# Gated expert sums on TensorE in the last stage of a hybrid decoder layer, with five residual tiles kept on chip

## The chip, the core and the metric

The kernel runs on one core of one Trainium2 chip. The metric is the device time of one launch in microseconds (us). The core has TensorE (PE, with its weight loads PEld), VectorE (DVE), ScalarE (ACT), GpSimd (POOL) and SyncE (SP); each works through its own queue in order and waits on semaphores for the others.

## The reference, cut to what matters

One layer: a mixer (a recurrent group and an attention group) with a residual, then a mixture of experts (two experts for each token), a residual, and a final norm. The change touches how the last two lines below are computed, on 2048 prompt tokens and 8 sample tokens of width 1024, all in float32:

```python
experts, gates = hier_route(hf, w_rg, w_re)          # two experts and two gates per token
yb = lax.map(run, (xb, blk_expert))                  # expert outputs, sorted by expert
contrib = yb[slot] * gates                           # gated
x = x + zeros.at[tok_sorted].add(contrib)            # residual + gate0*y0 + gate1*y1
y = x * rsqrt(mean(x * x) + eps) * norm_final_g      # final RMSNorm
```

## The kernel before

Tokens go in tiles of 128 (one token a partition): 16 prompt tiles, n = 0 to 15, and tile 16 with the 8 sample tokens. The program has five stages, one after the other, each with its own queues for the engines: projections and recurrence; prompt attention; output projection and routing (`project_out_and_route`); experts; and the last stage, `combine`. All order is written out by hand with semaphores.

The routing stage makes `xr = x + o_ps`, the residual row of a token, from the PSUM result of the output projection (L1719: two 128x512 adds a tile on VectorE), and stores it to the DRAM scratch `res`; two buffers `xr` take turns, and SP waits for a store before it loads the next input into the same buffer (`load_input`, L1326; `store`, L1333). Prompt attention has gathered copies of keys and queries in `kc` and `qc` (L975, L978).

The last stage, for each tile n:

- SP loads the residual rows from `res` into `acc` (6 buffers, L2273), and stores the finished tile (L2281).
- POOL gathers the two expert outputs of every token with two indirect DMAs into `part` (6 buffers of two, L2306).
- VectorE does `add(n, 0)` and `add(n, 1)` (L2334), each `acc = part * gate + acc` over 128x1024; then, of the tile before, `take_mean(n-1)` between the two adds (L2342) and `normalise(n-1)` behind them: a reciprocal (L2347), four one-column steps that refine it (L99 to L105) and `acc * rstd * gain` (L2355).
- ScalarE squares and sums `acc` of tile n (L2319) and takes the square root of the mean (L2323).

The order on VectorE is this loop:

```python
for n in range(TILES + 1):
    add(n, 0)
    if n:
        take_mean(n - 1)
    add(n, 1)
    if n:
        normalise(n - 1)
```

So the trip of a tile's mean to ScalarE and back (L2342, L2323, L2347) lies beside `add(n, 1)` of the next tile. TensorE has no work in this stage.

Of the kernel before, what the change touches and what calls it, by code (L numbers as in the profile page):

```python
# [7 lines left out]
F32 = mybir.dt.float32  # L8
# [8 lines left out]
P = 128  # L17
# [21 lines left out]
SLOT_BLOCKS = OUT_BLOCKS + 2  # L39
ROWS = SEQ + P  # L40


# [814 lines left out]
def prompt_attention(nc, A, S, O, R, W):  # L857
# [16 lines left out]
    with ExitStack() as ctx:  # L874
# [6 lines left out]
        blank = sb("blank", [CAP, D])  # L881
        kc = sb("kc", [P, 2, PAIRS, 4 * P])
        qc = sb("qc", [P, 2, PAIRS, P])
        masks = sb("masks", [P, 2 * P])
# [309 lines left out]
def project_out_and_route(nc, A, S, O, R, W):  # L1194

    with ExitStack() as ctx:
# [7 lines left out]
        catT = [sb(f"catT{i}", [P, KT, P]) for i in range(2)]  # L1204
        xr = [sb(f"xr{i}", [P, D]) for i in range(2)]
        parts = sb("parts4", [P, 2, 3 * ATH, ROW])
# [98 lines left out]
        def window(cache, d):  # L1305

            return cache[0].rearrange("b w h e -> b w (h e)")[:, WIN - P * d:WIN, :]\
                .rearrange("b (j r) e -> j b r e", r=d)[:, :, 0, :]

        @block.sync  # L1310
        def _(sp):
            def load_parts(n):
                u = n % 2
                sp.dma_start(parts[:, u].rearrange("p (k h) e -> p k (h e)", k=3),
                             S["att"][:, n * P:n * P + P, :].rearrange("k t e -> t k e")).then_inc(parts_in[u], 16)

            def load_cat(n):
                u = n % 2
                if n >= 2:
                    sp.wait_ge(o_done, 2 * n - 2)  # L1320
                if n < LAST:
                    sp.dma_start(catT[u][:, 0:HGH, :], S["catT"][:, :, n * P:n * P + P].rearrange("c p t -> p c t")).then_inc(cat_in[u], 16)

            def load_input(n):
                u = n % 2
                if n >= 2:  # L1326
                    sp.wait_ge(res_stored[u], 16 * (n // 2))
                if n == LAST:
                    sp.dma_start(xr[u][0:NS, :], A["x_sample"][:, 0, :]).then_inc(x_in[u], 16)
                else:  # L1330
                    sp.dma_start(xr[u][:], A["x_prompt"][0, n * P:n * P + P, :]).then_inc(x_in[u], 16)

            def store(n):  # L1333
                u = n % 2
                sp.wait_ge(x1_ready, 2 * n + 2)
                sp.wait_ge(h2_ready, n + 1)
                sp.dma_start(S["res"][n * P:n * P + P, :], xr[u][:]).then_inc(res_stored[u], 16)
                sp.dma_start(S["hrows"][n * P:n * P + P, :], h2[:, u, :]).then_inc(h_stored[u], 16)

            load_cat(0)  # L1340
            load_parts(0)
            load_parts(1)
            load_input(0)
            load_cat(1)
            load_input(1)
            for n in range(NT):
                if n + 2 < TILES:
                    sp.wait_ge(att_ready, n + 1)
                    load_parts(n + 2)
                if n >= 1:  # L1350
                    if n + 1 < NT:
                        load_cat(n + 1)
                    store(n - 1)
                    if n + 1 < NT:
                        load_input(n + 1)
                if n == 13:
                    sp.wait_ge(pv_done, 2)
                    sp.wait_ge(state_stored, 16)
                    load_expert(sp, A, "w_expert_gate", W["gate"][:, 0], 0, weights_in)
                    load_expert(sp, A, "w_expert_up", W["up"][:, 0], 0, weights_in)  # L1360
                if n == 14:
                    load_expert(sp, A, "w_expert_gate", W["gate"][:, 1], 1, weights_in)
                    load_expert(sp, A, "w_expert_up", W["up"][:, 1], 1, weights_in)
            store(LAST)
            sp.wait_ge(weights_in, 64)
            for u in range(2):
                sp.wait_ge(res_stored[u], 16 * (TILES // 2 + 1 - u))
                sp.wait_ge(h_stored[u], 16 * (TILES // 2 + 1 - u))
# [167 lines left out]
        def _(act):  # L1536
# [13 lines left out]
            for n in range(NT):  # L1550
# [4 lines left out]
                if n:  # L1555
                    act.wait_ge(rstd_ready, n)
                nc.scalar.activation(junk[:], xr[u][:], ACT.Square, accum_out=square_sum[:]).then_inc(squared, 1)
                act.wait_ge(mean_ready, n + 1)
# [4 lines left out]
                if n >= 2:  # L1563
                    act.wait_ge(h_stored[u], 16 * (n // 2))
                nc.scalar.activation(h2[:, u, :].rearrange("p (t q) -> p t q", t=KT), xr[u][:].rearrange("p (q t) -> p t q", t=KT),
                                     ACT.Copy, scale=rstd[:]).then_inc(h2_ready, 1)
# [25 lines left out]
        def _(dve):  # L1592
# [121 lines left out]
            def add_input(n, half):  # L1714
# [3 lines left out]
                c = slice(half * 512, half * 512 + 512)  # L1718
                nc.vector.tensor_tensor(xr[u][:, c], o_ps[half][:], xr[u][:, c], ALU.add).then_inc(x1_ready, 1)  # L1719

# [523 lines left out]


def combine(nc, A, S, R):

    with ExitStack() as ctx:
        sb = lambda n, s, d=F32: ctx.enter_context(nc.sbuf_tensor(n, s, d))
        sem = semaphores(nc, ctx)  # L2250
        gain = sb("final_gain", [P, D])
        part = [[sb(f"part{u}{k}", [P, D]) for k in range(2)] for u in range(DEEP)]
        acc = sb("acc7", [P, DEEP, D])
        junk = sb("junk7", [P, D], BF16)
        square_sum, mean, root, guess, tmp, rstd = (sb(n, [P, 2]) for n in ("ssq7", "mean7", "root7", "guess7", "tmp7", "rstd7"))
        still, carrier = sb("still7", [1, 1]), sb("carrier7", [1, 1])
        gain_in, still_ready, carried = sem("gain_in"), sem("still_ready7"), sem("carried7")
        res_in, out_stored = ([sem(f"{n}{u}") for u in range(DEEP)] for n in ("res_in7", "out_stored7"))
        parts_in = [[sem(f"part_in{u}{k}") for k in range(2)] for u in range(DEEP)]
        added, summed, squared, mean_ready, rooted, guessed, steps, rstd_ready, out_ready = (  # L2260
            sem(n + "7") for n in ("added", "summed", "squared", "mean_ready", "rooted", "guessed", "steps",
                                   "rstd_ready", "out_ready"))
        block = ctx.enter_context(nc.Block())
        size = lambda n: NS if n == TILES else P
        turn = lambda n: n // DEEP

        @block.sync
        def _(sp):
            def load(n):
                u, m = n % DEEP, size(n)  # L2270
                if n >= DEEP:
                    sp.wait_ge(out_stored[u], 16 * turn(n))
                sp.dma_start(acc[0:m, u, :], S["res"][n * P:n * P + m, :]).then_inc(res_in[u], 16)  # L2273

            def store(n):
                u = n % DEEP
                sp.wait_ge(out_ready, n + 1)
                if n == TILES:
                    sp.dma_start(A["y_sample"], acc[0:NS, u, :]).then_inc(out_stored[u], 16)
                else:  # L2280
                    sp.dma_start(A["y_prompt"][n * P:(n + 1) * P, :], acc[:, u, :]).then_inc(out_stored[u], 16)  # L2281

# [13 lines left out]
        def _(pool):  # L2296
            pool.wait_ge(still_ready, 1)
            for n in range(TILES + 1):
# [6 lines left out]
                for k in range(2):  # L2305
                    pool.indirect_dma_start(out=part[u][k][0:m, :], out_offset=None, in_=S["y_slots"],  # L2306
                                            in_offset=bass.IndirectOffsetOnAxis(ap=R["slots"][0:m, k, n:n + 1], axis=0))\
                        .then_inc(parts_in[u][k], 16)

        @block.scalar  # L2310
        def _(act):
            for n in range(TILES + 1):
                u, m, c = n % DEEP, size(n), slice(n % 2, n % 2 + 1)
# [3 lines left out]
                if n:  # L2317
                    act.wait_ge(squared, n)
                nc.scalar.activation(junk[0:m, :], acc[0:m, u, :], ACT.Square, accum_out=square_sum[0:m, c]).then_inc(squared, 1)  # L2319
                act.wait_ge(mean_ready, n + 1)  # L2320
                if n >= 2:
                    act.wait_ge(guessed, n - 1)
                nc.scalar.activation(root[0:m, c], mean[0:m, c], ACT.Sqrt).then_inc(rooted, 1)  # L2323

        @block.vector
        def _(dve):
            def add(n, k):
                u, m = n % DEEP, size(n)
                if k == 0:
                    dve.wait_ge(res_in[u], 16 * turn(n) + 16)  # L2330
                else:
                    dve.wait_ge(added, n + 1)
                dve.wait_ge(parts_in[u][k], 16 * turn(n) + 16)  # L2333
                nc.vector.scalar_tensor_tensor(acc[0:m, u, :], part[u][k][0:m, :], R["gates"][0:m, n, k:k + 1],  # L2334
                                               acc[0:m, u, :], ALU.mult, ALU.add).then_inc(added if k == 0 else summed, 1)

# [7 lines left out]
            def normalise(n):  # L2344
# [8 lines left out]
                if n == 0:  # L2353
                    dve.wait_ge(gain_in, 16)
                nc.vector.scalar_tensor_tensor(acc[0:m, u, :], acc[0:m, u, :], rstd[0:m, c], gain[0:m, :],  # L2355
                                               ALU.mult, ALU.mult).then_inc(out_ready, 1)

            nc.vector.memset(still[:], 0.0).then_inc(still_ready, 1)  # L2358
            for n in range(TILES + 1):
                add(n, 0)  # L2360
                if n:
                    take_mean(n - 1)
                add(n, 1)
                if n:
                    normalise(n - 1)
# [10 lines left out]
def build(nc, A, S):  # L2376
    project_and_hgrn(nc, A, S)
    with ExitStack() as ctx:
# [4 lines left out]
             "token_of": sb("token_of", [CAP, SLOT_BLOCKS], I32), "ident": sb("ident", [P, P], F32),  # L2383
             "ffn_gain": sb("ffn_gain", [P, KT], F32)}
        with ExitStack() as of_experts:
# [49 lines left out]
```

## Time and profile before

| | us |
|---|---|
| three runs | 2958.31, 2950.52, 2956.31; median 2956.31 |
| profiled execution, its own time | 2961.93 |
| its span | 2960.1 |
| last stage: first instruction on VectorE to end of the last normalise | 2863.75 to 2956.74 |
| PE / DVE / ACT / POOL busy over the span | 93% / 67% / 28% / 13% |

The shares of busy time are means over five stages with different limits: PE is busy 93% of the span and not at all in the last 100 us, where VectorE and the DMA queues work. What the change is worth is read in the last stage and, for the rows kept on chip, in the routing stage (about 1346 to 1728 us).

### The profile page before, as it was taken

The page shows a single profiled execution, that of the slowest core. Times are in us where ns is not written, and L with a number is a line of the kernel's source. Part 1 is how long each engine was busy: PE and PEld are TensorE (multiplying, and loading weights), DVE is VectorE, ACT ScalarE, POOL GpSimd, SP SyncE. Part 2 cuts the span into 40 slices and gives each one's busy share as a digit, 9 for nine tenths or more (in the row PEclk, how much of TensorE's full clock was granted, in tenths as well). Part 3 has the DMA queues.
Part 4 walks back from the last instruction along what each step waited for, and adds up shares of the span by engine and source line. Part 5 has one row for each costly group of instructions (what it writes and reads, how often), then busy time and mean ns, then how long its engine had stood idle before and what let it go on. Part 6 is the DMA issues. An engine that isn't in the chain of part 4 may idle for free. (4 is left out here: it accounts for less than half of the span.)

```text
span 2960.1 us, 47840 instructions
## 1 busy us (share of the span) xinstructions
PE 2747.5 (93%) x17665; PEld 1470.8 (50%) x17665; DVE 1978.6 (67%) x4067; ACT 834.9 (28%) x1765; POOL 393.6 (13%) x532
## 2 busy tenths in 40 slices
PE   8999999999999899997899959999999999999950
PEld 4555555555555488884455424444444444444420
DVE  5777677766777566665987467566566566656649
ACT  2222222222222255562543212222222222222122
POOL 1121111211112004341000000000000000000025
PEclk9999999999999899898999979999999999999975
DMA  8322332223322266547564449999999999999968
GB/s 307 133 82 82 113 120 93 81 81 117 118 91 81 83 187 201 159 140 234 175 219 172 189 157 409 411 407 417 411 408 412 415 411 411 412 411 409 407 238 350
DMA packets 192263, 722.00 MB, mean 244 GB/s; under 512 B 63008, under 2 KB 99888, under 8 KB 166576
## 3 DMA queue, kind: packets, MB, share of 16 engines
q1 hardware_dynamic: 161152, 610.19, 53.7%
q0 software_dynamic: 23568, 85.34, 8.4%
q10 hardware_dynamic: 7456, 25.37, 2.3%
q8 instruction: 47, 0.77, 0.1%
q14 instruction: 40, 0.33, 0.0%
HBM read 616.48 MB, written 171.47 MB: 266 GB/s over the span
## 5 line engine op out<-in xcount | busy, mean ns | idle before, releaser
L386 PE MATMUL z_ps<-w_in,xT 128*128 128x512 f32 x1792 | 790.0, 594 | 2.3 <-DMA w_in<-in_w_in_dram 2.3
L386 PEld LDWEIGHTS z_ps<-w_in,xT 128*128 128x128 f32 x1792 | 333.5, 191 | 379.0 <-issue 379.0
L2049 PE MATMUL a_ps<-w_gate,xT 128*64 128x512 f32 x1024 | 456.0, 598 | 3.4 <-DVE hidden L2149 2.8
L2049 PE MATMUL a_ps<-w_up,xT 128*64 128x512 f32 x1024 | 456.1, 599 | 0.0
L2133 DVE COPY hiddenT<-h_ps 128x384 f32<-128x384 f32 x64 | 35.7, 558 | 375.5 <-PE h_ps L2067 375.5
L2049 PEld LDWEIGHTS a_ps<-w_gate,xT 128*64 128x64 f32 x1024 | 135.7, 137 | 286.9 <-issue 285.9
L1409 PE MATMUL o_ps<-w_out,catT 128*128 128x512 f32 x544 | 249.8, 614 | 13.5 <-DMA catT<-scratch_catT 6.7
L2077 PE MATMUL ya_ps<-w_down,hiddenT 128*64 128x512 f32 x1024 | 235.4, 602 | 1.3 <-ACT y L2006 1.3
L2058 PE MATMUL b_ps<-w_up,xT 128*32 128x256 f32 x2048 | 233.4, 381 | 0.0
L2058 PE MATMUL b_ps<-w_gate,xT 128*32 128x256 f32 x2048 | 233.4, 380 | 0.0
L2145 DVE RECIPROCAL sig_a<-sig_a 64x512 f32<-64x512 f32 x64 | 214.1, 3345 | 2.2
L1070 ACT ACTIVATE probs<-probs,att_rows 128x256 f32<-128x256 f32 (+1 forms) x384 | 143.6, 449 | 119.7 <-DVE att_rows L1104 119.7
L1104 DVE CUSTOM_DVE_ANT_0 probs<-s_ps,masks 128x256 f32<-128x256 f32 (+1 forms) x384 | 115.9, 362 | 89.6 <-PE s_ps L1009 74.2
L1409 PEld LDWEIGHTS o_ps<-w_out,catT 128*128 128x128 f32 x544 | 104.9, 198 | 136.3 <-issue 123.3
L2003 ACT ACTIVATE y<-ya_ps 64x512 f32<-64x512 f32 x128 | 75.8, 592 | 328.8 <-PE yb_ps L2081 327.2
L1045 PE MATMUL ao_ps<-v,probsT 128*128 128x65 f32 x1200 | 155.6, 285 | 4.0 <-DVE probsT L1113 4.0
L1045 PEld LDWEIGHTS ao_ps<-v,probsT 128*128 128x128 f32 x1200 | 145.1, 198 | 25.6 <-issue 22.1
L2058 PEld LDWEIGHTS b_ps<-w_gate,xT 128*32 128x32 f32 x2048 | 114.1, 110 | 84.0
L1984 POOL TENSOR_TENSOR carrier<-still 1x1 f32<-1x1 f32 x66 | 12.1, 183 | 999.8 <-DVE index L2118 999.2
L2077 PEld LDWEIGHTS ya_ps<-w_down,hiddenT 128*64 128x64 f32 x1024 | 68.2, 137 | 138.1 <-issue 136.7
L2049 PEld LDWEIGHTS a_ps<-w_up,xT 128*64 128x64 f32 x1024 | 135.8, 137 | 0.0
L701 DVE TENSOR_REDUCE attn<-masked 128x128 f32<-128x1024 f32 x64 | 122.8, 1919 | 4.6
(370 smaller groups left out, 4120.4 us busy)
## 6 DMA issues: line engine op xcount, KB each, us to landing
w_gate<-in_w_expert_gate_dram SPq DMA_DIRECT2D x64, 2048.0 KB, 9.0
w_up<-in_w_expert_up_dram SPq DMA_DIRECT2D x64, 2048.0 KB, 15.0
w_down<-in_w_expert_down_dram SPq DMA_DIRECT2D x64, 2048.0 KB, 15.9
scratch_y_slots<-y ACTq DMA_DIRECT2D x64, 384.0 KB, 10.5
scratch_y_slots<-blank POOLq DMA_DIRECT2D x6, 2688.0 KB, 15.0
w_in<-in_w_in_dram SPq DMA_DIRECT2D x7, 2048.0 KB, 17.9
scratch_att<-att_rows SPq DMA_DIRECT2D x48, 264.0 KB, 2.2
parts<-scratch_att SPq DMA_DIRECT2D x16, 792.0 KB, 5.6
```

The costliest lines, as they stand in the source:

```text
L386: last = nc.tensor.matmul(z_ps[(u + g) % 2][:], xT[:, u, t, :], w_in[:, t, Z_COLUMN[g]:Z_COLUMN[g] + 512], start=(t == 0), stop=(t == KT - 1))
L701: nc.vector.reduce_sum(attn[:, h % 2, :], masked[:].rearrange("p l t -> p t l"), axis=AX.X)\
L1045: last = nc.tensor.matmul(out, probsT[:, g % 2, a, at:at + P], v1[:, x % V_SLOTS, h, :], start=(j == 0), stop=(j == len(tiles) - 1))
L1070: last = nc.scalar.activation(probs[:, g % 2, a, at], probs[:, g % 2, a, at], ACT.Exp, scale=-1.0, bias=rows[:, k % ROWS_HELD, h, ROW - 1: ...
L1104: last = nc.vector.tensor_tensor_reduce(probs[:, g % 2, a, at], s_ps[g % 2][a][:, at], masks[:, 2 * P - n:], 1.0, FAR, ALU.add, ALU.min, r ...
L1409: last = nc.tensor.matmul(o_ps[half][:], catT[n % 2][:, c, :], w_out[:, c, half * 512:half * 512 + 512], start=(c == 0), stop=(c == KT - 1))
L2003: nc.scalar.activation(y[0:WIDE, u, k * 512:k * 512 + 512], ya_ps[k * WIDE:(k + 1) * WIDE, :], ACT.Copy)\
L2049: last = nc.tensor.matmul(a_ps[k * WIDE:(k + 1) * WIDE, :], xT[:, u, c, 0:WIDE], w[:, u, c, :], start=(c == 0), stop=(c == KT - 1))
L2058: last = nc.tensor.matmul(b_ps[k * REST:(k + 1) * REST, :], xT[:, u, c, WIDE:CAP], w[:, u, c, k % 2 * Q:k % 2 * Q + Q], start=(c == 0), st ...
L2077: nc.tensor.matmul(ya_ps[k * WIDE:(k + 1) * WIDE, :], hiddenT[:, c, 0:WIDE], w_down[:, u, c, k * 512:k * 512 + 512], start=(c == 0), stop= ...
L2133: nc.vector.tensor_copy(hiddenT[:], h_ps[:]).then_inc(hiddenT_ready, 1)
L2145: nc.vector.reciprocal(sig_a[:], sig_a[:]).then_inc(sig_a_steps, 1)
```

## The change

1. A tile `held` of five times 128x1024 lives through all stages from prompt attention on. In the routing stage, tiles 11 to 15 get their input loaded into it and their residual row formed in it; these five are neither stored to `res` nor loaded from it. `kc` and `qc` of prompt attention become views of its memory.
2. In the last stage ScalarE makes, for each tile and each of the two experts, a 128x128 matrix with the gates on its diagonal (`weigh`: identity times gate, L2357 of the new kernel). TensorE multiplies it with the gathered rows: four 128x512 matmuls a tile, two of each half in one PSUM bank, so that the bank holds gate0*y0 + gate1*y1 (L2345). Two pairs of banks and two pairs of matrices take turns.
3. VectorE adds the two PSUM halves to the residual row (L2385: two 128x512 adds in place of two 128x1024 multiply-adds), and `take_mean(n-1)` and `normalise(n-1)` both follow `add(n)`.

```diff
+        xr = [R["held"][:, n - TILES + HELD, :] if is_held(n) else two_rows[n % 2][:] for n in range(NT)]
...
             def load_input(n):
                 u = n % 2
-                if n >= 2:
-                    sp.wait_ge(res_stored[u], 16 * (n // 2))
+                if not is_held(n) and n >= 2:
+                    sp.wait_ge(res_stored[u], 16 * stores_of(u, n))
...
-                sp.dma_start(S["res"][n * P:n * P + P, :], xr[u][:]).then_inc(res_stored[u], 16)
+                if not is_held(n):
+                    sp.dma_start(S["res"][n * P:n * P + P, :], xr[n]).then_inc(res_stored[u], 16)
...
+def is_held(n):
+
+    return TILES - HELD <= n < TILES
...
+        @block.tensor
+        def _(pe):
+            for n in range(TILES + 1):
+                u, m, v = n % DEEP, size(n), n % 2
+                pe.wait_ge(weights_ready, 2 * n + 2)
+                for k in range(2):
+                    pe.wait_ge(parts_in[u][k], 16 * turn(n) + 16)
+                    if k == 0 and n >= 2:
+                        pe.wait_ge(summed, n - 1)
+                    for half in range(2):
+                        last = nc.tensor.matmul(o_ps[v][half][0:m, :], weight[0:m, v, k, 0:m],
+                                                part[u][k][0:m, half * 512:half * 512 + 512], start=(k == 0), stop=(k == 1))
+                last.then_inc(mixed, 1)
...
+            def weigh(n):
+
+                v = n % 2
+                if n >= 2:
+                    act.wait_ge(mixed, n - 1)
+                for k in range(2):
+                    nc.scalar.activation(weight[:, v, k, :], ident[:], ACT.Copy, scale=R["gates"][:, n, k:k + 1]).then_inc(weights_ready, 1)
+
+            weigh(0)
+            weigh(1)
...
                 nc.scalar.activation(root[0:m, c], mean[0:m, c], ACT.Sqrt).then_inc(rooted, 1)
+                if n + 2 <= TILES:
+                    weigh(n + 2)
...
-            def add(n, k):
+            def add(n):
                 u, m = n % DEEP, size(n)
-                if k == 0:
-                    dve.wait_ge(res_in[u], 16 * turn(n) + 16)
-                else:
-                    dve.wait_ge(added, n + 1)
-                dve.wait_ge(parts_in[u][k], 16 * turn(n) + 16)
-                nc.vector.scalar_tensor_tensor(acc[0:m, u, :], part[u][k][0:m, :], R["gates"][0:m, n, k:k + 1],
-                                               acc[0:m, u, :], ALU.mult, ALU.add).then_inc(added if k == 0 else summed, 1)
+                if not is_held(n):
+                    dve.wait_ge(res_in[u], 16 * loads_of(u, n))
+                dve.wait_ge(mixed, n + 1)
+                for half in range(2):
+                    of = rows(n)[:, half * 512:half * 512 + 512]
+                    last = nc.vector.tensor_tensor(of, o_ps[n % 2][half][0:m, :], of, ALU.add)
+                last.then_inc(summed, 1)
...
             for n in range(TILES + 1):
-                add(n, 0)
+                add(n)
                 if n:
                     take_mean(n - 1)
-                add(n, 1)
-                if n:
                     normalise(n - 1)
```

On ScalarE the last stage reads, before, for tiles 0 to 2 (`junk` is the square, `root` the square root):

```order
L2319 ACTIVATE junk,ssq<-acc 128x1024
L2323 ACT_TABLE_LOAD
L2323 ACTIVATE root<-mean 128x1
L2319 ACTIVATE junk,ssq<-acc 128x1024
L2323 ACTIVATE root<-mean 128x1
```

and in the changed kernel, from the same place (`weight` is the gate matrix; the first four are those of tiles 0 and 1, the next two those of tile 2):

```order
L2357 ACTIVATE weight<-ident,gates 128x128 x4
L2368 ACTIVATE junk,ssq<-acc 128x1024
L2372 ACT_TABLE_LOAD
L2372 ACTIVATE root<-mean 128x1
L2357 ACTIVATE weight<-ident,gates 128x128 x2
L2368 ACTIVATE junk,ssq<-acc 128x1024
L2372 ACTIVATE root<-mean 128x1
L2357 ACTIVATE weight<-ident,gates 128x128 x2
```

The matrices of tile n+2 stand behind the root of tile n.

On VectorE one turn of the loop reads, before (`guess` to `rstd` are the steps of the reciprocal root of the tile before):

```order
L2334 SCALAR_TENSOR_TENSOR acc<-part,gates,acc 128x1024
L2342 TENSOR_SCALAR mean<-ssq 128x1
L2334 SCALAR_TENSOR_TENSOR acc<-part,gates,acc 128x1024
L2347 RECIPROCAL guess<-root 128x1
L99 TENSOR_TENSOR tmp<-guess 128x1
L101 TENSOR_TENSOR tmp<-tmp,mean 128x1
L103 TENSOR_SCALAR tmp<-tmp 128x1
L105 TENSOR_TENSOR rstd<-guess,tmp 128x1
L2355 SCALAR_TENSOR_TENSOR acc<-acc,rstd,final_gain 128x1024
```

and in the changed kernel, of a tile whose rows are held:

```order
L2385 TENSOR_TENSOR held<-o_ps,held 128x512 x2
L2393 TENSOR_SCALAR mean<-ssq 128x1
L2398 RECIPROCAL guess<-root 128x1
L100 TENSOR_TENSOR tmp<-guess 128x1
L102 TENSOR_TENSOR tmp<-tmp,mean 128x1
L104 TENSOR_SCALAR tmp<-tmp 128x1
L106 TENSOR_TENSOR rstd<-guess,tmp 128x1
L2406 SCALAR_TENSOR_TENSOR held<-held,rstd,final_gain 128x1024
```

The add that stood between the mean and the reciprocal is gone, and both of the tile before now stand behind the add of this tile.

## Rows read from the trace of the kernel before

**Rows 1.** Window, DMA summary and a wait (us, times, longest) of the last stage

```profile
2900.00:2905.00 5.00, 0.00 (x0) 0.00 (x0) 4.83 (x10) 1.35 (x3) 4.52 (x4) 0.50 1.02 419
DMA packets 9459, 34.24 MB, mean 353 GB/s; under 512 B 1104, under 2 KB 1104, under 8 KB 9456
DVE acc L2334 <- DMA part<-scratch_y_slots,slots: 12.8, 4, 9.3
```

**Rows 2.** Timeline: start, us, engine, line; VectorE through one tile

```profile
2902.68 1.28 DVE L2334 SCALAR_TENSOR_TENSOR acc<-part,gates,acc 128x1024 f32<-128x1024 f32 x1
2903.88 0.15 DVE L2342 TENSOR_SCALAR mean<-ssq 128x1 f32<-128x1 f32 x1
...
2905.20 0.16 DVE L2347 RECIPROCAL guess<-root 128x1 f32<-128x1 f32 x1
2906.16 1.29 DVE L2355 SCALAR_TENSOR_TENSOR acc<-acc,rstd,final_gain 128x1024 f32<-128x1024 f32 x1
2907.36 1.28 DVE L2334 SCALAR_TENSOR_TENSOR acc<-part,gates,acc 128x1024 f32<-128x1024 f32 x1
```

**Rows 3.** Timeline: the second add of tile 1 and what it waited for

```profile
2880.58 1.28 DVE L2334 SCALAR_TENSOR_TENSOR acc<-part,gates,acc 128x1024 f32<-128x1024 f32 x1 [1.13 <-DMA part<-scratch_y_slots,slots]
```

**Rows 4.** Timeline: mean, root and normalise of the last tile

```profile
2954.16 0.13 DVE L2342 TENSOR_SCALAR mean<-ssq 8x1 f32<-8x1 f32 x1
2954.33 0.20 ACT L2323 ACTIVATE root<-mean 8x1 f32<-8x1 f32 x1 [1.06 <-DVE mean L2342]
2954.57 0.15 DVE L2347 RECIPROCAL guess<-root 8x1 f32<-8x1 f32 x1 [0.27 <-ACT root L2323]
2955.47 1.27 DVE L2355 SCALAR_TENSOR_TENSOR acc<-acc,rstd,final_gain 8x1024 f32<-8x1024 f32 x1
```

**Rows 5.** Groups and timeline: operations of the added kinds in the routing stage

```profile
L1719 DVE TENSOR_TENSOR xr<-o_ps,xr 128x512 f32<-128x512 f32 x34 | 23.4, 687 | 50.1 <-PE o_ps L1409 50.1
1693.75 1.28 DVE L1674 TENSOR_TENSOR h2T<-t_ps,ffn_gain 128x512 f32<-128x512 f32 x2
L1573 ACT ACTIVATE w_up<-w_up,s_cols 128x128 f32<-128x128 f32 x32 | 9.5, 402 | 0.0
1406.54 9.46 ACT L1573 ACTIVATE w_up<-w_up,s_cols 128x128 f32<-128x128 f32 x32
```

**Rows 6.** Line L1409, output projection: matmuls after a pause and in full run

```profile
1683.38 0.50 PEld L1409 LDWEIGHTS o_ps<-w_out,catT 128*128 128x128 f32 x2 [6.03 <-DVE catT L1795]
L1409 PE MATMUL o_ps<-w_out,catT x3: 1061/1061/1061, 1685.2 to 1687.0; 128*128 128x512 f32 x3
1686.10 0.34 PEld L1409 LDWEIGHTS o_ps<-w_out,catT 128*128 128x128 f32 x1 [0.52 <-issue]
1693.86 0.30 PEld L1409 LDWEIGHTS o_ps<-w_out,catT 128*128 128x128 f32 x2
1695.26 0.19 PEld L1409 LDWEIGHTS o_ps<-w_out,catT 128*128 128x128 f32 x1 [0.24 <-issue]
L1409 PE MATMUL o_ps<-w_out,catT x544: 592/593/1224, 1349.8 to 1700.4; 128*128 128x512 f32 x182
```

**Rows 7.** Windows: TensorE's busy time and granted clock around pauses

```profile
1712.00:1716.00 4.00, 3.05 (x15) 3.08 (x15) 1.77 (x8) 0.00 (x0) 0.00 (x0) 0.50 0.32 123
1716.00:1720.00 4.00, 0.93 (x5) 0.54 (x4) 2.96 (x20) 0.60 (x3) 0.00 (x0) 0.50 0.00 0
2849.00:2850.00 1.00, 0.70 (x2) 0.30 (x4) 0.00 (x0) 0.25 (x1) 0.00 (x0) 0.51 0.00 0
2853.00:2854.00 1.00, 1.00 (x8) 0.28 (x4) 0.00 (x0) 0.00 (x0) 0.00 (x0) 1.00 0.00 0
2856.00:2857.00 1.00, 0.35 (x8) 0.00 (x0) 0.00 (x0) 0.49 (x1) 0.00 (x0) 1.00 0.00 0
2858.00:2859.00 1.00, 0.00 (x0) 0.00 (x0) 0.00 (x0) 0.93 (x4) 0.00 (x0) 1.00 0.00 0
```

**Rows 8.** Waits of the SP queue in the routing stage

```profile
SPq L1331 <- DMA scratch_res<-xr: 50.7, 14, 7.9
```

More of the change, by code:

```diff
@@ L40 @@
 ROWS = SEQ + P
+HELD = 5
 ZF, ZQ, ZV, ZK, ZA, ZW, ZG = range(7)
@@ L881, in prompt_attention @@
         blank = sb("blank", [CAP, D])
-        kc = sb("kc", [P, 2, PAIRS, 4 * P])
-        qc = sb("qc", [P, 2, PAIRS, P])
+        spare = R["held"][:].rearrange("p n d -> p (n d)")
+        kc = spare[:, 0:8 * PAIRS * P].rearrange("p (u c t) -> p u c t", u=2, c=PAIRS)
+        qc = spare[:, 8 * PAIRS * P:10 * PAIRS * P].rearrange("p (u c t) -> p u c t", u=2, c=PAIRS)
         masks = sb("masks", [P, 2 * P])
@@ L1204, in project_out_and_route @@
         catT = [sb(f"catT{i}", [P, KT, P]) for i in range(2)]
-        xr = [sb(f"xr{i}", [P, D]) for i in range(2)]
+        two_rows = [sb(f"xr{i}", [P, D]) for i in range(2)]
+        xr = [R["held"][:, n - TILES + HELD, :] if is_held(n) else two_rows[n % 2][:] for n in range(NT)]
         parts = sb("parts4", [P, 2, 3 * ATH, ROW])
@@ L1308, in window, with stores_of @@
                 .rearrange("b (j r) e -> j b r e", r=d)[:, :, 0, :]
+        def stores_of(u, n):
+            return len([m for m in range(u, n, 2) if not is_held(m)])
         @block.sync
@@ L1325, in load_input @@
                 u = n % 2
-                if n >= 2:
-                    sp.wait_ge(res_stored[u], 16 * (n // 2))
+                if not is_held(n) and n >= 2:
+                    sp.wait_ge(res_stored[u], 16 * stores_of(u, n))
                 if n == LAST:
-                    sp.dma_start(xr[u][0:NS, :], A["x_sample"][:, 0, :]).then_inc(x_in[u], 16)
+                    sp.dma_start(xr[n][0:NS, :], A["x_sample"][:, 0, :]).then_inc(x_in[u], 16)
                 else:
-                    sp.dma_start(xr[u][:], A["x_prompt"][0, n * P:n * P + P, :]).then_inc(x_in[u], 16)
+                    sp.dma_start(xr[n], A["x_prompt"][0, n * P:n * P + P, :]).then_inc(x_in[u], 16)
             def store(n):
@@ L1366, in _ @@
             for u in range(2):
-                sp.wait_ge(res_stored[u], 16 * (TILES // 2 + 1 - u))
+                sp.wait_ge(res_stored[u], 16 * stores_of(u, NT))
                 sp.wait_ge(h_stored[u], 16 * (TILES // 2 + 1 - u))
@@ L1556, in _ @@
                     act.wait_ge(rstd_ready, n)
-                nc.scalar.activation(junk[:], xr[u][:], ACT.Square, accum_out=square_sum[:]).then_inc(squared, 1)
+                nc.scalar.activation(junk[:], xr[n], ACT.Square, accum_out=square_sum[:]).then_inc(squared, 1)
                 act.wait_ge(mean_ready, n + 1)
@@ L1564, in _ @@
                     act.wait_ge(h_stored[u], 16 * (n // 2))
-                nc.scalar.activation(h2[:, u, :].rearrange("p (t q) -> p t q", t=KT), xr[u][:].rearrange("p (q t) -> p t q", t=KT),
+                nc.scalar.activation(h2[:, u, :].rearrange("p (t q) -> p t q", t=KT), xr[n].rearrange("p (q t) -> p t q", t=KT),
                                      ACT.Copy, scale=rstd[:]).then_inc(h2_ready, 1)
@@ L1718, in add_input @@
                 c = slice(half * 512, half * 512 + 512)
-                nc.vector.tensor_tensor(xr[u][:, c], o_ps[half][:], xr[u][:, c], ALU.add).then_inc(x1_ready, 1)
+                nc.vector.tensor_tensor(xr[n][:, c], o_ps[half][:], xr[n][:, c], ALU.add).then_inc(x1_ready, 1)
             def sample_piece(n):
@@ L2249, in combine @@
         sb = lambda n, s, d=F32: ctx.enter_context(nc.sbuf_tensor(n, s, d))
+        nc_psum = lambda n: ctx.enter_context(nc.psum_tensor(n, [P, 512], F32))
         sem = semaphores(nc, ctx)
@@ L2255, in combine @@
         square_sum, mean, root, guess, tmp, rstd = (sb(n, [P, 2]) for n in ("ssq7", "mean7", "root7", "guess7", "tmp7", "rstd7"))
+        ident = R["ident"]
+        weight = sb("weight7", [P, 2, 2, P])
+        o_ps = [[nc_psum(f"o_ps7{v}{half}") for half in range(2)] for v in range(2)]
+        weights_ready, mixed = sem("weights_ready7"), sem("mixed7")
         still, carrier = sb("still7", [1, 1]), sb("carrier7", [1, 1])
@@ L2259, in combine @@
         parts_in = [[sem(f"part_in{u}{k}") for k in range(2)] for u in range(DEEP)]
-        added, summed, squared, mean_ready, rooted, guessed, steps, rstd_ready, out_ready = (
-            sem(n + "7") for n in ("added", "summed", "squared", "mean_ready", "rooted", "guessed", "steps",
+        summed, squared, mean_ready, rooted, guessed, steps, rstd_ready, out_ready = (
+            sem(n + "7") for n in ("summed", "squared", "mean_ready", "rooted", "guessed", "steps",
                                    "rstd_ready", "out_ready"))
@@ L2265, in combine, with rows @@
         turn = lambda n: n // DEEP
+        loads_of = lambda u, n: len([m for m in range(u, n + 1, DEEP) if not is_held(m)])
+        def rows(n):
+            return R["held"][:, n - TILES + HELD, :] if is_held(n) else acc[0:size(n), n % DEEP, :]
         @block.sync
@@ L2270, in load @@
                 u, m = n % DEEP, size(n)
+                if is_held(n):
+                    return
                 if n >= DEEP:
                     sp.wait_ge(out_stored[u], 16 * turn(n))
-                sp.dma_start(acc[0:m, u, :], S["res"][n * P:n * P + m, :]).then_inc(res_in[u], 16)
+                sp.dma_start(rows(n), S["res"][n * P:n * P + m, :]).then_inc(res_in[u], 16)
             def store(n):
@@ L2278, in store @@
                 if n == TILES:
-                    sp.dma_start(A["y_sample"], acc[0:NS, u, :]).then_inc(out_stored[u], 16)
+                    sp.dma_start(A["y_sample"], rows(n)).then_inc(out_stored[u], 16)
                 else:
-                    sp.dma_start(A["y_prompt"][n * P:(n + 1) * P, :], acc[:, u, :]).then_inc(out_stored[u], 16)
+                    sp.dma_start(A["y_prompt"][n * P:(n + 1) * P, :], rows(n)).then_inc(out_stored[u], 16)
             for n in range(2):
@@ L2318, in _ @@
                     act.wait_ge(squared, n)
-                nc.scalar.activation(junk[0:m, :], acc[0:m, u, :], ACT.Square, accum_out=square_sum[0:m, c]).then_inc(squared, 1)
+                nc.scalar.activation(junk[0:m, :], rows(n), ACT.Square, accum_out=square_sum[0:m, c]).then_inc(squared, 1)
                 act.wait_ge(mean_ready, n + 1)
@@ L2354, in normalise @@
                     dve.wait_ge(gain_in, 16)
-                nc.vector.scalar_tensor_tensor(acc[0:m, u, :], acc[0:m, u, :], rstd[0:m, c], gain[0:m, :],
+                nc.vector.scalar_tensor_tensor(rows(n), rows(n), rstd[0:m, c], gain[0:m, :],
                                                ALU.mult, ALU.mult).then_inc(out_ready, 1)
@@ L2383, in build @@
              "token_of": sb("token_of", [CAP, SLOT_BLOCKS], I32), "ident": sb("ident", [P, P], F32),
-             "ffn_gain": sb("ffn_gain", [P, KT], F32)}
+             "ffn_gain": sb("ffn_gain", [P, KT], F32), "held": sb("held", [P, HELD, D], F32)}
         with ExitStack() as of_experts:
```

## The prediction, written before the changed kernel ran

> **What bounds the kernel now.** I read the windows first, then the chain of waits that ended last, then the timeline of one tile, and last the waits of SP and the windows with TensorE's clock. In a window of the last stage (columns: busy time of PE, PEld, DVE, ACT, POOL; granted clock; DMA share; GB/s) VectorE is busy 4.83 of 5 us, TensorE has nothing to do and stands at the lower of its two levels, 0.50 or 1.2 GHz, and the DMA engines are full at 419 GB/s [rows 1]. The chain of waits runs through VectorE from the first gathered rows to the end, so there the stage is VectorE's. One tile takes 2907.36 - 2902.68 = 4.68 us: a gated add that starts 1.20 us before the mean behind it, 1.32 from the mean to the reciprocal with the second gated add between, 0.96 to the normalise and 1.20 to the next tile [rows 2]. ScalarE's root costs nothing, since the second add lies beside it. The reader should also see what is absent: the adds wait for gathered rows four times in the whole stage, 12.8 us, 9.3 of it before the first one [rows 1], and by the timeline these are the four adds of tiles 0 and 1; after that the DMA engines are full and nobody waits for them, because rows are fetched six tiles ahead.
>
> **What goes, tile by tile.** Two multiply-adds of 1.28 go; two 128x512 adds from PSUM come. The routing stage has the same add, 0.687 us each, and a pair of that size takes 1.28 [rows 5]; it lets the next instruction start about 1.20 behind its start, as an add of 1.28 does in rows 2. So VectorE saves about 1.3 us of adds. It pays something back: mean and reciprocal now stand side by side, and nothing lies beside the trip to ScalarE. On the last tile, where nothing does so today either, mean to reciprocal takes 2954.57 - 2954.16 = 0.41 [rows 4]. VectorE alone would need 1.20 + 0.41 + 0.90 (reciprocal to normalise) + 1.20 = 3.71 a tile, 0.97 less than now.
>
> **What comes in a row.** But VectorE is no longer alone. The order says: the matrices of tile n+1 stand on ScalarE behind the root of tile n-1; that root waits for the mean of n-1; that mean stands on VectorE behind the add of n. So from one add to the next everything below is in sequence, though there are two pairs of matrices and banks, and TensorE can't work ahead. From the start of add(n):
> - pair of adds to the mean: 1.20 (by the pattern of the adds before) [rows 2, 5];
> - mean to the end of the root: 0.17 + 0.20 = 0.37 [rows 4], so 1.57;
> - two matrices: 32 such 128x128 scalings by a column take 9.46 us, one 0.40, so a step of (9.46 - 0.40) / 31 = 0.29, and one starts 0.11 before the one ahead ends [rows 5]. 1.57 - 0.11 + 0.29 + 0.40 = 2.15;
> - a wake-up of TensorE: 0.1 (mean to root and root to reciprocal show 0.04 [rows 4]; I take more, since PE's times are modelled), so 2.25;
> - four matmuls of 128x128 by 128x512. L1409 is that same shape. After a pause they run from the first weight load at 1683.38 to the fourth start at 1686.10 and its 1.061: 3.78 us. In full run it is 1693.86 to 1695.26 and 0.593: 1.99 us [rows 6]. These are the two bounds of this term;
> - wake-up of VectorE: 0.1.
>
> The period from one add to the next is so 2.25 + 3.78 + 0.1 = 6.1 us at the low level and 2.25 + 1.99 + 0.1 = 4.3 at the full one, against 4.68 now. VectorE's own 3.71 lies inside both.
>
> The Trainium skill (FP8 and Floating Point Precision, section TensorE Precision Notes) speaks against this change more than the trace does: it counts four passes through the array for true FP32. By that rule, as an estimate, 512 columns would take 4 x 512 / 2.4 GHz = 0.85 us at the full level and 1.7 at the low one, and the period at the low level would be near 9.5 us. The rows do not agree: a step is (1695.26 - 1693.86) / 3 = 0.47 us or less in full run [rows 6]; the sum goes by the rows.
>
> **Which level.** TensorE enters the stage at 0.50 after a pause. Its last matmul before ends about 2856.4 (0.35 of 2856 to 2857); the clock still stood at 1.00 in 2858 to 2859 [rows 7] and is 0.50 in the stage [rows 1]. Rising took work without gaps: matmuls from 2849.3 ran at 0.51 and at 1.00 only by 2853. Work with gaps did not raise it: busy 3.05 of 4 us and then 0.93 of 4 stayed at 0.50 both times [rows 7]. In the new loop TensorE works 3.78 us and then waits 2.3. A burst is about as long as the work without gaps ahead of that rise, 2849.3 to 2853, so a rise is to be expected now and then near a burst's end, where it is worth little, with a pause right behind it. I count two of fifteen periods' matmuls at the full level, 2 x 1.79 = 3.6 us back; the bounds are none and all fifteen, 26.9.
>
> **The sum.** Tile 1's second rows land at 2880.58 [rows 3]. Its last two matmuls follow at the low level, 0.1 + 0.86 + 0.15 + 1.06 and 0.1 to VectorE: add(1) starts near 2882.8. (Tile 1's matrices are made ahead, so this one is set by the DMA.) Fifteen periods of 6.1 to add(16): 2974.3. The end: 1.20 to the mean of 15, 0.41, 0.90, 1.20, then 0.41, 0.90 and 1.27 for tile 16: 6.3. So 2980.6, against 2955.47 + 1.27 = 2956.74 now [rows 4]: 24 later, less 3.6, is 20.3 later. Behind it stands the same last store as now.
>
> **The rest is worth nothing on the path.** Five stores of 512 KB go from the routing stage, and SP no longer waits for them before five loads (50.7 us over 14 waits today, 3.6 each [rows 8]). But the add that needs those rows waited for the output projection alone, 50.1 us [rows 5], never for its input. If that cover failed, five loads 3.6 us earlier would give at most 18 us; I take 0. Five loads of 512 KB less in the last stage free 2.6 MB at 419 GB/s, 6.3 us of DMA time, in a stage where VectorE doesn't wait for them; a slower loop leaves them more slack. `kc` and `qc` as views change no instruction. The first four matrices lie in the 9.3 us in which VectorE waits for the first gathered rows [rows 1]. ScalarE, busy 1.35 of 5 us now [rows 1], gets two matrices, 0.7 us, more for each tile.
>
> In all the profiled execution would take 2961.9 + 20.3 = 2982. It is 5.6 above the median of the runs shown, 2956.3, so for the median I say 2977.
>
> **The rivals.**
> - *TensorE warm throughout* (the other side: not slower). If the short pauses keep the clock at 1.00 once it rose, the period is 4.3, below the present one. Add(1) near 2881.8, 15 x 4.3 and 6.3: 2952.6, 4 us earlier, 2952. For it: pauses of 2.3 us are shorter than the stretch in which the clock held after 2856.4 [rows 7]. Against it: TensorE starts low, and in 1712 to 1720 work with gaps left it low. It decides from the point where more than about 13 of 15 bursts run at the full level (24 / 1.79). Chance 0.09.
> - *Half and half*: the clock goes up and down through the stage, five to ten of fifteen bursts at the full level: 24 - 9 to 24 - 18, 6 to 15 slower, 2962 to 2971. Chance 0.11.
> - *The chain doesn't bind*: the matrices come early enough, TensorE works a tile ahead, and VectorE's 3.71 (or TensorE's 3.78) sets the pace: 2882.8 + 15 x 3.78 + 6.3 = 2945.8, 11 earlier, 2945. The DMA engines would just allow it: (34.24 - 2.62) MB at 419 GB/s are 75.5 us from about 2865. Only the order speaks against it, but plainly. Chance 0.05.
> - *Slower still*: no burst is ever raised and each wake-up costs 0.2 more: 24 + 6 = 30, 2986. Chance 0.03.
>
> **The numbers.** The likeliest, chance 0.72: 2977, its own range 2971 to 2984 (none to three bursts raised, and the runs' own spread). The range for 8 in 10 is 2958 to 2985: it leaves out the warm rival, the one in which the chain doesn't bind, and the slowest. About 0.3% (9 us) is what a measurement of this kernel tells from no change. Slower by more than that: 0.72 + 0.08 (most of half and half) + 0.03 = 0.83. Within it: the warm rival and the rest of half and half, 0.12. Faster: 0.05.
>
> **What would show it.** In the profile after: L2385 pairs 6.1 apart and waiting for PE o_ps; L2345's matmuls at 1061 ns for the most part and a granted clock near 0.5 in windows of the last stage; TensorE idle before each tile until ScalarE's second matrix; matrices starting right behind the root; the DMA share no longer full. Wrong, if the adds stand 4.3 or less apart, if the matmuls of a tile start before the add of the tile before has ended, or if the time moves in the routing stage.

## The result, and the profile after

| | us |
|---|---|
| changed kernel, four runs | 2980.59, 2985.5, 2990.4, 2992.68; median 2987.95 |
| kernel before, beside it | median 2954.91 (2950.52 to 2958.31) |
| ratio, with 95% interval | 1.011 (1.0088 to 1.0132) |
| predicted | 2977, range 2958 to 2985 |

The kernel is slower by 33 us. The direction was right, and 2988 lies 3 us above the range. The profiled execution of the changed kernel took 2980.59 us.

I read the same views again. First the stage's length. The last stage begins with VectorE's memset of `still`, in the trace of before

```profile
2863.75 0.06 DVE L2358 MEMSET still<- 1x1 f32 x1 [15.03 <-PEq L80]
```

and in that of the changed kernel

```profile
2849.48 0.06 DVE L2409 MEMSET still<- 1x1 f32 x1 [14.90 <-PEq L81]
```

To the end of the span that is 2960.1 - 2863.75 = 96.4 us before and 2978.6 - 2849.48 = 129.1 after: 32.8 us more, as much as the medians differ (33.0); the changed kernel run again has 38.2 more, with medians 38.1 apart. That the stage begins 14.3 us earlier in this profile is another matter: the same kernel run again begins it 8.2 us later (last section).

Next the page's shares of the chain that ended last, of before and of the changed kernel:

```profile
DVE 1%; issue 1%; DMA 0%; POOL 0%; DVEq 0%; ACT 0%
PE 2%; DVE 1%; issue 0%; DMA 0%; ACT 0%; POOL 0%; DVEq 0%
```

TensorE, absent from this stage before, now stands ahead of VectorE there. The waits between 2840 and 2980 (us in total, times, longest) say who waits for whom:

```profile
ACT root L2372 <- DVE mean L2393: 76.6, 17, 5.9
...
PEld o_ps L2345 <- ACT weight L2357: 47.0, 15, 3.2
DVE acc L2385 <- PE o_ps L2345: 44.8, 12, 14.6
...
DVE held L2385 <- PE o_ps L2345: 15.2, 5, 3.8
```

That is a ring: VectorE waits for TensorE, TensorE for ScalarE's matrices, ScalarE for VectorE's mean. In rows 1 VectorE waited four times in the stage for gathered rows; now each of its 17 adds waits for TensorE. One turn of the ring, in the timeline (start, us, engine, line):

```profile
2874.47 1.29 DVE L2385 TENSOR_TENSOR acc<-o_ps,acc 128x512 f32<-128x512 f32 x2 [2.15 <-PE o_ps L2345]
2875.67 0.14 DVE L2393 TENSOR_SCALAR mean<-ssq 128x1 f32<-128x1 f32 x1
2875.85 0.20 ACT L2372 ACTIVATE root<-mean 128x1 f32<-128x1 f32 x1 [4.20 <-DVE mean L2393]
2875.96 0.68 ACT L2357 ACTIVATE weight<-ident,gates 128x128 f32<-128x128 f32 x2
...
2876.69 3.70 PE L2345 MATMUL o_ps<-part,weight 128*128 128x512 f32 x8 [2.33 <-ACT weight L2357]
...
2880.50 1.29 DVE L2385 TENSOR_TENSOR acc<-o_ps,acc 128x512 f32<-128x512 f32 x2 [2.16 <-PE o_ps L2345]
```

The period is 2880.50 - 2874.47 = 6.03 us in place of 4.68 [rows 2]. Look at the matmul row: it counts eight instructions, where the code issues four calls. This burst (the matmuls of one tile) ran at TensorE's full level; others are longer:

```profile
2888.75 5.40 PE L2345 MATMUL o_ps<-part,weight 128*128 128x512 f32 x8 [2.33 <-ACT weight L2357]
```

From tile 1 on the adds start 6.03, 6.03, 6.03, 7.73, 6.03, 7.72, 6.03, 7.73, 6.03, 7.66, 5.96, 7.65, 5.97, 7.65 and 6.57 us apart, 100.8 in all against 15 x 4.68 = 70.2. The clock says why some are longer (windows; columns as in rows 1, granted clock behind the five engines):

```profile
2880.00:2886.00 6.00, 3.67 (x9) 1.44 (x8) 3.43 (x9) 1.82 (x5) 2.87 (x3) 1.00 1.03 421
...
2888.00:2889.00 1.00, 0.25 (x1) 0.25 (x2) 0.71 (x5) 1.00 (x4) 0.85 (x2) 1.00 1.02 418
2890.00:2891.00 1.00, 1.00 (x2) 0.34 (x1) 0.40 (x1) 0.00 (x0) 1.00 (x1) 0.50 1.01 414
2893.00:2894.00 1.00, 1.00 (x3) 0.19 (x1) 0.00 (x0) 0.00 (x0) 0.00 (x0) 1.00 1.00 410
...
2910.00:2915.00 5.00, 3.70 (x8) 1.44 (x8) 2.71 (x6) 1.22 (x3) 2.40 (x2) 1.00 0.72 210
```

In a period of 7.7 us the clock is still at 1.00 in the pause and at the burst's start (2888.75), falls to 0.50 within the burst, and is back at 1.00 before the burst ends. The DMA engines are at 0.72 in 2910 to 2915, 61 to 66 us into the stage; as far into it, the kernel before still had them full (1.03 in 2925 to 2930). No add waits for a DMA any more.

### The profile page after: what moved, and what is told of

It is laid out like the page before. It is cut to its first block and busy times, and to the rows that moved or that the text cites. A ratio compares the mean times of both kernels' runs of the same rounds, so it can differ in the third digit from the quotient of the medians.

```text
span 2978.6 us, 48131 instructions
## 1 busy us (share of the span) xinstructions
PE 2810.1 (94%) x17801; PEld 1488.7 (50%) x17801; DVE 1959.9 (66%) x4067; ACT 843.8 (28%) x1799; POOL 376.6 (13%) x532
## 5 line engine op out<-in xcount | busy, mean ns | idle before, releaser
L1417 PEld LDWEIGHTS o_ps<-w_out,catT 128*128 128x128 f32 x544 | 103.5, 196 | 134.6 <-issue 121.8
```

Of the source, the lines that this page charges most:

```text
L1417: last = nc.tensor.matmul(o_ps[half][:], catT[n % 2][:, c, :], w_out[:, c, half * 512:half * 512 + 512], start=(c == 0), stop=(c == KT - 1))
```

## The experiments

Theory: the loss is the ring, with eight matmul instructions in it. Rivals: TensorE's work itself is the bound; the rows that stay on chip take part in the loss; the long periods are not the clock's. This table holds, for every run, the median, the ratio to the kernel before with its interval, and from the profile the time from the memset to the end of the span.

| kernel | median us | ratio | last stage us |
|---|---|---|---|
| before, beside the others | 2954.91 to 2955.79 | 1 | 96.4 |
| changed | 2987.95 | 1.011 (1.0088 to 1.0132) | 129.1 |
| changed, run again | 2993.36 | 1.0124 (1.0103 to 1.0146) | 134.6 |
| sums_only | 2995.23 | 1.0132 (1.0106 to 1.0158) | 135.2 |
| held_only | 2951.69 | 0.9996 (0.9982 to 1.001) | 96.2 |
| one_expert | 2977.29 | 1.0076 (1.0051 to 1.0101) | 114.8 |
| warm | 2980.1 | 1.0096 (1.0075 to 1.0117) | 121.0 |
| ahead | 2947.08 | 0.9975 (0.9963 to 0.9987) | 89.9 |
| ahead_no_held | 2953.59 | 0.9995 (0.9982 to 1.0007) | 94.6 |
| ahead_split | 2949.08 | 0.9978 (0.9964 to 0.9992) | 88.9 |

**Break the ring.**

```diff
                 nc.scalar.activation(junk[0:m, :], rows(n), ACT.Square, accum_out=square_sum[0:m, c]).then_inc(squared, 1)
+                if n + 2 <= TILES:
+                    weigh(n + 2)
                 act.wait_ge(mean_ready, n + 1)
...
                 nc.scalar.activation(root[0:m, c], mean[0:m, c], ACT.Sqrt).then_inc(rooted, 1)
-                if n + 2 <= TILES:
-                    weigh(n + 2)
```

> The two gate matrices of tile n+2 are issued on ScalarE right behind the square of tile n, ahead of the wait for the mean, in place of behind the root; nothing else differs from the changed kernel. Theory (the last stage is one serial chain: add, mean, root, matrices, eight matmul instructions, add; 6.03 us a tile): TensorE then works a tile ahead, the add no longer waits for matrices, and the pace is the larger of VectorE's 3.7 us and TensorE's 8 x 0.43 = 3.4 us: fifteen periods fall from 100.8 us to about 56, the DMA engines (31.6 MB at 419 GB/s = 75.5 us from about 2865) become the next limit, and the kernel takes 2944 to 2950 us. Rival (TensorE's matmuls alone are the bound, at a clock that keeps falling, 8 x 0.855 = 6.8 us a tile): no change, about 2988.

Measured: 2947.08, 41 us below the changed kernel's median, with 39 us less in the last stage; by its ratio it is 0.25% faster than the kernel before, a small gain, but its interval lies below 1. The matrices now lie ahead of the mean, and TensorE's row runs through tile after tile, with the adds 3.79 us apart:

```profile
2878.61 11.80 PE L2345 MATMUL o_ps<-part,weight 128*128 128x512 f32 x25
...
2886.46 1.28 DVE L2385 TENSOR_TENSOR acc<-o_ps,acc 128x512 f32<-128x512 f32 x2
2890.25 1.28 DVE L2385 TENSOR_TENSOR acc<-o_ps,acc 128x512 f32<-128x512 f32 x2
```

Ten of the sixteen adds behind the first start 3.78 or 3.79 us after the one before; from tile 7 on they stand 4.68 to 4.99 apart four times and 4.1 once, behind residual rows that come late:

```profile
DVE acc L2385 <- PE o_ps L2345: 17.7, 2, 14.7
...
DVE acc L2385 <- DMA acc<-scratch_res: 4.1, 4, 1.1
```

There the DMA engines are the limit, at 1.03 and 420 GB/s:

```profile
2905.00:2910.00 5.00, 3.70 (x8) 1.44 (x8) 3.47 (x10) 1.87 (x8) 2.91 (x4) 1.00 1.03 420
```

So the same matmuls, at 1.00 from 2875 to 2930, cost nothing once they lie beside VectorE: the place of two instructions in ScalarE's queue was worth 41 us. TensorE as the bound is refuted.

**Only the rows kept on chip.** The last stage has its multiply-adds back:

```diff
+                nc.vector.scalar_tensor_tensor(rows(n), part[u][k][0:m, :], R["gates"][0:m, n, k:k + 1],
+                                               rows(n), ALU.mult, ALU.add).then_inc(added if k == 0 else summed, 1)
...
-        @block.tensor
```

> The multiply-adds of the kernel before stand in the last stage again (no gate matrices, no matmuls there); the five tiles' rows that stay on chip, and kc and qc as views of their room, remain. Theory (all of the loss is in the combine's chain): same as the kernel before, 2950 to 2960 us, the routing stage within 2 us of before. Rival (rows that stay on chip, or the views, cost something earlier or later): a part of the 33 us shows, 2965 or more. Second rival (they gain something: no waits for stores in the routing stage, less DMA in the last one): under 2946.

Measured: 2951.69, the same as before, and 96.2 us in the last stage. In the routing stage SP waits less for stores, 34.6 us over 9 waits against 50.7 over 14 [rows 8]:

```profile
SPq L1338 <- DMA scratch_res<-xr: 34.6, 9, 8.4
```

and the time does not move: these waits were covered. From the first to the last residual add the routing stage takes 329.5 us here and 335.6 in the profile of before. That is more than the 2 us that I had allowed, but it is not the rows: sums_only, below, stores and loads all of them and takes 329.9. Of the 6.1 us, 5.7 lie ahead of tile 11, the first whose rows stay; why the one profile of before is longer there is open. Of the rivals, neither the cost nor the gain is there.

**Only the sums on TensorE.**

```diff
 def is_held(n):
-    return TILES - HELD <= n < TILES
+    return False
```

> The gated sums on TensorE as in the changed kernel, but no tile's rows stay on chip: all go out and come back by DMA as in the kernel before. Theory: same as the changed kernel, 2980 to 2993 us, with a period of 6.03 us at the full clock. Rival (the rows that stay give the changed kernel something, or cost it something): 6 us or more away from it, on either side.

Measured: 2995.23, 2 us above what I expected; the interval of its ratio overlaps the changed kernel's, and the changed kernel run again took 2993.36. Its periods alternate 7.73 and 6.03 from tile 1 to the end, seven of them long, and the last is 9.32. The changed kernel run again has as many long ones, and 134.6 us in the last stage against 135.2: the rows held are not to be seen in it. That the long periods are the clock's is shown by the run that fills the pauses, below.

**Half of the matmuls.** Two calls a tile in place of four.

```diff
-                    for half in range(2):
-                        last = nc.tensor.matmul(o_ps[v][half][0:m, :], weight[0:m, v, k, 0:m],
-                                                part[u][k][0:m, half * 512:half * 512 + 512], start=(k == 0), stop=(k == 1))
+                    last = nc.tensor.matmul(o_ps[v][k][0:m, :], weight[0:m, v, 0, 0:m],
+                                            part[u][0][0:m, k * 512:k * 512 + 512], start=True, stop=True)
```

> Leaves out the second expert's product in the last stage (so four matmul instructions a tile in place of eight); both matrices are still made and both gathers still waited for. Theory (a call with f32 operands of 512 columns is two instructions of 0.43 us at the full level, 0.855 at the low one, and they stand in the chain): the period falls from 6.03 by 4 x 0.43 = 1.72 us to 4.3 at the full level, 2962 us; if the shorter bursts leave the clock at its low level, the period is 2.2 + 3.5 + 0.1 = 5.8 and the kernel takes about 2980. In either case the add still waits for the matmuls. Rival (the chain is not set by the matmuls but by the gathered rows or by VectorE): no change from the changed kernel.

Measured: 2977.29, near the 2980 that I expected at the low level. Two calls are four instructions in the trace, and at the low level they take what I had given to four calls:

```profile
2897.90 3.78 PE L2344 MATMUL o_ps<-part,weight 128*128 128x512 f32 x4 [2.33 <-ACT weight L2356]
2904.01 3.78 PE L2344 MATMUL o_ps<-part,weight 128*128 128x512 f32 x4 [2.33 <-ACT weight L2356]
```

These two stand 6.11 us apart: the period of 6.1 that I predicted, in a kernel with half the matmuls. It also shows the clock. Over 50 us of the loop the granted clock is 0.60,

```profile
2885.00:2935.00 50.00, 29.78 (x35) 9.60 (x36) 29.98 (x81) 16.43 (x45) 24.85 (x27) 0.60 0.96 370
```

and 0.86 over the same 50 us of the changed kernel:

```profile
2885.00:2935.00 50.00, 33.69 (x60) 12.77 (x58) 24.06 (x63) 12.78 (x35) 19.31 (x22) 0.86 0.81 291
```

**Fill TensorE's pauses.** Two calls more behind each tile's matmuls, whose results nobody reads:

```diff
                 last.then_inc(mixed, 1)
+                if n == 0:
+                    pe.wait_ge(gain_in, 16)
+                for half in range(2):
+                    nc.tensor.matmul(idle_ps[half][:], ident[:], gain[:, half * 512:half * 512 + 512], start=True, stop=True)
```

> The changed kernel with two extra matmul calls (four instructions of 0.43 us at the full level, results used nowhere) behind each tile's eight, in the 2.33 us in which TensorE waits for the next matrices. Theory (the periods of 7.7 us in the changed kernel are the serial chain of 6.03 plus matmuls that run partly at the lower clock after the pauses): with the pauses down to 0.6 us the clock stays at 1.00, all periods are 6.03 us, fifteen of them 90.5 in place of 100.8: 10 us faster than the changed kernel, about 2978. Rival (the long periods come from something else in the chain): periods of 7.7 remain, no change. Second rival (the extra matmuls get in the way of the chain): slower than the changed kernel by 1 us a tile or more.

> The changed kernel as it is, beside the one with extra matmuls on the same chip. Every theory: 2980 to 2993 us, with a period of 6.03 us at the full clock and of up to 7.7 where a part of the matmuls runs at the lower one.

Measured: 2980.1 against 2993.36 for the changed kernel on the same chip. The intervals of the two ratios overlap a little, so the loops decide: more matmuls made the last stage 13.6 us shorter. Fourteen periods lie between 5.96 and 6.04, the last is 7.24; the changed kernel beside it has seven of 7.65 to 7.73 and a last one of 9.24. The pause ahead of each burst is down to 0.61 us, and the clock stays up:

```profile
2921.66 3.70 PE L2346 MATMUL o_ps<-part,weight 128*128 128x512 f32 x8 [0.61 <-ACT weight L2362]
```

```profile
2880.00:2930.00 50.00, 45.09 (x102) 18.38 (x101) 28.58 (x73) 15.04 (x42) 23.71 (x25) 1.00 0.91 336
```

So the long periods are the clock's; they cost 100.8 - 15 x 6.03 = 10 us in the first profile of the changed kernel and 13.9 between these two loops, tile 1 to tile 16. What is left at 1.00, 2980 against 2955 and 121.0 us against 96.4 in the last stage, is the ring itself.

**The rows kept on chip, in the fast loop.** `is_held` is False again, in the version with the matrices ahead.

> The version with the matrices ahead of the mean (2947 us), but no tile's rows stay on chip. Theory (rows that stay on chip are worth nothing in a loop that doesn't wait for the DMA engines, and what they save of DMA time in one that does): the DMA engines have 2.62 MB more in the last stage, 6.3 us at 419 GB/s; the periods of 4.7 to 5.0 us, in which the add waits for residual rows, go on past the twelfth tile, five more by 1.2 us each: about 6 us slower than with the rows held, 2953. Rival (the DMA engines catch up behind the loop, where they are empty anyway): no change, 2947. Second rival (the routing stage gains from the stores that go): over 10 us slower.

Measured: 2953.59, level with the kernel before and 6.5 us above the version with held rows, 4.7 us of it in the last stage. The two ran on different chips, and the intervals of their ratios overlap a little, so the size is rough. The waits for residual rows are twice as long:

```profile
DVE acc L2385 <- DMA acc<-scratch_res: 8.1, 7, 2.2
```

This is the one place where the held rows seem to be worth something: where the DMA engines are the limit, fewer bytes are time.

**Hide the root's trip as well.**

```diff
                     last = nc.vector.tensor_tensor(of, o_ps[n % 2][half][0:m, :], of, ALU.add)
+                    if half == 0 and n:
+                        take_mean(n - 1)
...
                 if n:
-                    take_mean(n - 1)
                     normalise(n - 1)
```

> The version with the matrices ahead of the mean (2947 us), with the mean of tile n-1 issued between the two half adds of tile n, so that the trip to ScalarE's root lies beside the second half add. Theory: VectorE's 3.78 us a tile loses up to 0.4 and meets TensorE's 8 x 0.43 = 3.44; where the DMA engines are full (tiles 7 to 11) nothing is gained; eleven periods by 0.2 to 0.34 make 2 to 4 us, 2943 to 2945. Rival (what is gained ahead of the stretch with full DMA engines is waited for in it): 1 to 2 us, not to be told from none.

Measured: 2949.08, not to be told from the version without it. The first periods fall to 3.49 as expected; then four tiles stand 4.86 to 5.00 apart, and the wait for residual rows grows from 4.1 us to

```profile
DVE acc L2385 <- DMA acc<-scratch_res: 5.8, 4, 1.5
```

The rival holds: the loop runs sooner into the same full DMA engines, and the last stage is 1.0 us shorter.

## Why the prediction was wrong

**The step that failed** is the term "four matmuls of 128x128 by 128x512 [...] 3.78 us [...] 1.99 us". The rows were real, but each call with float32 operands is two instructions in the trace, and I had counted four instructions as four calls. The count stood in my own rows: L1409 has 544 matmuls [rows 6], and 17 tiles with two halves and eight accumulation steps are 272 calls. The right sizes are eight instructions, 3.70 us at the full level (measured), and 6.91 where nearly a whole burst runs at the low one, here the sample tile's in the changed kernel run again:

```profile
2975.89 6.91 PE L2345 MATMUL o_ps<-part,weight 8*8 8x512 f32 x8 [2.26 <-ACT weight L2357]
```

The Trainium skill (FP8 and Floating Point Precision, section TensorE Precision Notes) had this right with its four passes for true FP32, and so had the prediction's estimate from it, 0.85 us a call at the full level. I wrote that the rows do not agree. They do: a step is (3.70 - 0.59) / 7 = 0.44 us, and two of them make a call. No rival of mine had a ring with calls of that length.

**The second step that failed** is "I count two of fifteen periods' matmuls at the full level". It rested on the first: bursts of four instructions do stay low for the most part (0.60 with half the matmuls), bursts of eight do not (0.86). I had expected the pause to take a risen clock away at once; the windows show it at 1.00 through a pause, and after a long burst it held through the whole next one. The sign that I had named, a granted clock near 0.5, did not come. Measured were eight periods wholly at the full level, six that lost about 1.7 us, and one between. That meets the condition of "half and half" (five to ten), which I had priced at 2962 to 2971, with the same wrong unit. The two errors pull in opposite directions. Eight instructions at the low level throughout would be 2.25 + 6.91 + 0.1 = 9.3 a period; the measured mean is 100.8 / 15 = 6.7, and my 6.1 came close by luck. The predicted loop was 15 x 6.1 - 3.6 = 87.9 us, the measured one 100.8: the 12.9 us between them take 2977 to 2990, where 2988 was measured.

**What held**, term by term:

- Add to mean 1.20, predicted 1.20. Add to the end of the second matrix 2875.96 + 0.68 - 2874.47 = 2.17, predicted 2.15. Add to TensorE's start 2.22, predicted 2.25. Its last matmul to the add 0.11, predicted 0.1. The serial chain, read from the order alone, is as the prediction has it.
- From add(16) to the last normalise's end 6.36, predicted 6.3. The first matrices are free.
- Add(1) stands 18.96 us behind the memset, predicted 2882.8 - 2863.75 = 19.05. That is luck: I had two instructions at the low level behind the last gathered rows, 2.2 us with the wake-ups, and the trace has four at the full level, 2868.44 - 2866.35 = 2.09 with the wake-up. In the run again it is 20.03.
- VectorE alone 3.71 a tile: 3.78 where the loop does not wait. Mean to reciprocal is 0.41, as predicted; reciprocal to normalise is 0.97 for 128 rows (0.96 already in rows 2), where I had taken the 0.90 of the 8-row tile.
- Nothing from the rows on chip: held_only and sums_only show it for both stages.
- "The chain doesn't bind", 2945, given 0.05 for the changed kernel, is the kernel that two moved lines make: 2947. That the DMA engines would then just allow it held but for about 4 us of waits.
- "TensorE warm throughout" would have given 2952 by my 4.3 a period. With the clock at 1.00 the period is 6.03 and the kernel takes 2980, so not even that makes the change free.

Not settled: how much of the 2 us between the version ahead and its forecast of 2945 is the DMA engines' and how much the spread of earlier stages.

## What to carry to other kernels

Two pairs of buffers buy no overlap if the instruction that fills them stands in a queue behind a wait for this tile's result: follow the order round, and where it closes, put the filling ahead of the wait. Before an instruction's duration goes into a sum, divide the trace's count by the calls in the code; a group's total is safe where the unit is not. Here the work moved to an idle engine cost its whole latency as long as it was in the ring, and nothing once it was not.

## What the hardware did that I had not expected

- A 128x512 call with float32 operands took 0.88 us at TensorE's full level, as two instructions with 0.44 us from one to the next.
- The granted clock followed the work between equal pauses: with pauses of 2.33 us it was 0.60 with four instructions a burst and 0.86 with eight; with pauses of 0.61 us it was 1.00. With eight, it did not fall in the pause: it stood at 1.00 until a burst had begun, was 0.50 in the middle of it, and then stayed at 1.00 through the next pause and the next burst, so that periods of 7.73 and 6.03 take turns.
- The time at which the last stage begins varies with no edit behind it: 2849.5 for the changed kernel and 2857.7 for the same kernel run again. The kernel before has one profile, 2863.8, and its 23 runs beside that second one spread over 15 us (2949.27 to 2964.45). TensorE's granted clock in prompt attention (1150 to 1220 us) goes with it: 0.93 to 0.95 where the stage begins by 2851.6, 0.83 to 0.88 where it begins at 2857.7 to 2863.8, for ten profiles. Before and the changed kernel, over these 70 us (granted clock is the third number from the end):

```profile
1150.00:1220.00 70.00, 66.14 (x471) 57.03 (x470) 37.99 (x161) 33.83 (x79) 33.24 (x44) 0.83 0.67 211
```

```profile
1150.00:1220.00 70.00, 66.15 (x538) 57.54 (x538) 43.59 (x183) 39.10 (x91) 35.26 (x47) 0.95 0.73 226
```

  What sets that clock is open. Two profiles should be compared by stages, not by their ends.
